# Two transformer blocks on one core: the even attention with the difference heads' pairs first, index weights beside the latents, router logits by expert

## The edit

The router's logits are summed with experts on the partitions and tokens on the columns, the bias is added there by VectorE, and two transposes bring them back; the tokens' first transposes run in between. The marker matmul behind the expert pass goes, and VectorE waits on the last combine. The eight columns of index weights are loaded and multiplied beside the latent columns (kind "W") and not in two passes of their own. sum_third, turn_row, copy_row and take_third of the even stage move back by one step each. In the even attention the difference heads' pairs come first; their squares are summed into four groups of 32 partitions, so that variance, root and reciprocal work on 256 columns in place of 1,024, inside the loop over pairs; after it the reciprocals are spread by four matmuls and multiplied in. The index mask is added to the maps of two heads at a time in the first four turns of the loop.

```diff
-            group("even", w[:, 512:a], "T", hT, ckv_tok)
+            group("even", w[:, 512:a], "W", hT, ckv_tok, beside=w[:, kk:b])
             group("even", w[:, a:i], "F", hT, qidx)
-            group("even", w[:, i:b], "I", hT, None)
+            group("even", w[:, i:kk], "I", hT, None)
...
+        diff_std = view(SM_END + DIFF_HEADS * T, T)
...
+        PAIR_ORDER = {"even": [4, 5, 6, 7, 0, 1, 2, 3], "odd": list(range(PAIRS_OF))}
...
-                    sp.dma_start(slot[:, 0:nk, 64:64 + cols], w).then_inc(w_loaded[n % 3], 16)
+                    sp.dma_start(slot[:, 0:nk, 64:128], w).then_inc(w_loaded[n % 3], 16)
+                elif g["kind"] == "W":
+                    sp.dma_start(slot[:, 0:nk, 0:cols], w).then_inc(w_loaded[n % 3], 16)
+                    sp.dma_start(slot[:, 0:nk, cols:cols + IDX_HEADS], g["beside"].rearrange("(k p) n -> p k n", p=P),
+                                 allow_slow_non_contiguous=True).then_inc(w_loaded[n % 3], 16)
...
+            sp.dma_start(route_b[0:GROUPS, :], I["moe_b_grp"][0].rearrange("(n a) -> n a", a=1)).then_inc(named("route_loaded"), 16)
+            sp.dma_start(route_b[GROUPS:ROUTES, :], I["moe_b_exp"][0].rearrange("(n a) -> n a", a=1)).then_inc(named("route_loaded"), 16)
...
+                elif g["kind"] == "W":
+                    step(act.activation(g["dst"], ps[:, b:b + 2, 0:cols], ACT.Copy))
+                    act.activation(widx[:, :, :], ps[:, b:b + 2, cols:cols + IDX_HEADS], ACT.Copy,
+                                   scale=IDX_HEADS ** -0.5).then_inc(proj_out, 1)
                 else:
-                    step(act.activation(kidx[:, :], ps[:, b, 0:T], ACT.Copy))
-                    act.activation(widx[:, :, :], ps[:, b + 1, 0:16].rearrange("p (t h) -> p t h", t=NT), ACT.Copy,
-                                   scale=IDX_HEADS ** -0.5).then_inc(proj_out, 1)
+                    act.activation(kidx[:, :], ps[:, b, 0:T], ACT.Copy).then_inc(proj_out, 1)
...
+                    if stage == "even" and i == PAIRS_OF - 1:
+                        act.wait_ge(named("pair_weighed"), DIFF_HEADS)
+                        act.activation(diff_sq.rearrange("p h t -> p (h t)"), ps[:, 2:4, :].rearrange("p b n -> p (b n)"),
+                                       ACT.Square).then_inc(named("diff_sq_done"), 1)
+                        act.wait_ge(named("subln_made"), 1)
+                        act.activation(oT[:, 4:8, :].rearrange("p h t -> p (h t)"), ps[:, 2:4, :].rearrange("p b n -> p (b n)"),
+                                       ACT.Copy, scale=subln_col[:, 0:1]).then_inc(named("diff_scaled"), 1)
+                    if stage == "even" and i == PAIRS_OF + 1:
+                        act.wait_ge(named("diff_var_done"), 1)
+                        act.activation(diff_std, diff_std, ACT.Sqrt).then_inc(named("diff_std_done"), 1)
+                    if i >= 3 and not is_diff(stage, order[i - 3]):
...
+            act.wait_ge(ada_sums, 7)
             softmax_attention("even")
 
-            act.wait_ge(named("pair_weighed"), PAIRS_OF)
-            act.wait_ge(ada_sums, 7)
-            act.activation(diff_sq.rearrange("p h t -> p (h t)"), ps[:, 2:4, :].rearrange("p b n -> p (b n)"),
-                           ACT.Square).then_inc(named("diff_sq_done"), 1)
-            act.wait_ge(named("diff_var_done"), 1)
-            act.activation(diff_std[:, :, :], diff_std[:, :, :], ACT.Sqrt).then_inc(named("diff_std_done"), 1)
...
+                elif g["kind"] in "TW":
+                    cols += IDX_HEADS if g["kind"] == "W" else 0
...
-                        pe.matmul(ps[:, b, 0:T], w[:, k, 0:P], src[:, k, :], start=(k == 0), stop=(k == nk - 1))
-                    for t in range(NT):
-                        for k in range(nk):
-                            last = pe.matmul(ps[:, b + 1, t * 8:(t + 1) * 8], src[:, k, t * P:(t + 1) * P], w[:, k, P:P + 8],
-                                             start=(k == 0), stop=(k == nk - 1))
+                        last = pe.matmul(ps[:, b, 0:T], w[:, k, 0:P], src[:, k, :], start=(k == 0), stop=(k == nk - 1))
...
-            pe.wait_ge(named("route_loaded"), 64)
-            for t in range(NT):
-                o = ps[:, 4, t * 64:t * 64 + GROUPS + EXPERTS]
-                for k in range(KC):
-                    pe.matmul(o, hT[:, k, t * P:(t + 1) * P], route_w[:, k, :], start=(k == 0), stop=False)
-                last = pe.matmul(o, ones[0:1, :], route_b[0:1, :], start=False, stop=True)
-            last.then_inc(named("logits_done"), 1)
-            for b in range(4):
+            def turn_tokens(b):
+
                 for k in range(4):
                     last = pe.transpose(ps[:, b, k * P:(k + 1) * P], hT[:, 4 * (b % 2) + k, (b // 2) * P:(b // 2 + 1) * P],
                                         ident[:, :])
                 last.then_inc(named("ht_psum"), 1)
+
+            transpose_norm("moe")
+            hT_made("moe")
+            pe.wait_ge(named("route_loaded"), 64)
+            for k in range(KC):
+                last = pe.matmul(ps[0:ROUTES, 4, 0:T], route_w[:, k, :], hT[:, k, :], start=(k == 0), stop=(k == KC - 1))
+            last.then_inc(named("logits_summed"), 1)
+            turn_tokens(0)
+            pe.wait_ge(named("logits_biased"), 1)
+            for t in range(NT):
+                last = pe.transpose(ps[:, 4, t * 64:t * 64 + ROUTES], logits_T[0:ROUTES, t * P:(t + 1) * P], ident[0:ROUTES, 0:ROUTES])
+            last.then_inc(named("logits_done"), 1)
+            for b in range(1, 4):
+                turn_tokens(b)
             make_row("moe", 6)
 
...
-            pe.matmul(ps[0:1, 4, 0:1], zeros[:, 0:1], ones[:, 0:1], start=True, stop=True).then_inc(named("moe_combined"), 1)
...
+                    if stage == "even" and i == PAIRS_OF:
+                        pe.wait_ge(named("diff_sq_done"), 1)
+                        for h in range(DIFF_HEADS):
+                            last = pe.matmul(ps[32 * h:32 * (h + 1), 7, 0:T], ones[:, 0:32], diff_sq[:, h, :], start=True, stop=True,
+                                             skip_group_check=True)
+                        last.then_inc(named("diff_summed"), 1)
                     if i >= 3:
                         weigh(i - 3)
...
-            sum_third(4)
             pe.wait_ge(proj_out, even[2][0] + 1)
             for i in range(4):
                 idx_scores(2 * i)
                 idx_scores(2 * i + 1)
                 project(*even[3 + i])
                 if i in (0, 2):
+                    sum_third(4 + i // 2)
+                if i in (1, 3):
                     turn_row(4 + i // 2)
-                if i in (1, 3):
-                    sum_third(5 + i // 2)
             pe.wait_ge(named("ckvT_ready"), 1)
             project(*even[7])
+            sum_third(6)
             project(*even[8])
             turn_row(6)
             pe.wait_ge(proj_out, even[8][0] + 1)
             pe.wait_ge(named("idx_relu_done"), IDX_HEADS)
             softmax_attention("even")
             make_row("even", 0)
-            pe.wait_ge(named("diff_sq_done"), 1)
-            for half in range(2):
-                last = pe.matmul(ps[:, 4 + half, :], ones[:, :], diff_sq[:, 2 * half:2 * half + 2, :].rearrange("p h t -> p (h t)"),
-                                 start=True, stop=True)
-            last.then_inc(named("diff_summed"), 1)
+            pe.wait_ge(named("diff_inv_made"), 1)
+            pe.wait_ge(named("diff_scaled"), 1)
+            for h in range(DIFF_HEADS):
+                last = pe.matmul(ps[:, 2 + h // 2, h % 2 * T:(h % 2 + 1) * T], ident[:, 32 * h:32 * h + 1].broadcast_to([P, P]),
+                                 diff_std, start=True, stop=True, skip_group_check=True)
+            last.then_inc(named("diff_spread"), 1)
             pe.wait_ge(named("diff_out"), 1)
...
                 moe_pass(p)
+                dve.wait_ge(named("comb_done"), p * EXPERTS + EXPERTS)
+                dve.memset(most[:, 7:8], 0.0)
 
             def moe_route():
+                dve.wait_ge(named("route_loaded"), 64)
+                dve.wait_ge(named("logits_summed"), 1)
+                dve.tensor_scalar(logits_T[0:ROUTES, :], ps[0:ROUTES, 4, 0:T], route_b[0:ROUTES, 0:1], None, ALU.add
+                                  ).then_inc(named("logits_biased"), 1)
                 step(dve.memset(grp_logit[:, :, :], LOWEST))
                 dve.wait_ge(named("logits_done"), 1)
...
-            dve.wait_ge(named("moe_combined"), 1)
+            dve.wait_ge(named("comb_done"), EXPERTS)
...
+                    if stage == "even" and i == PAIRS_OF:
+                        dve.wait_ge(named("diff_summed"), 1)
+                        dve.tensor_scalar(diff_std, ps[:, 7, 0:T], 0.5 / HEAD, EPS, ALU.mult, ALU.add).then_inc(named("diff_var_done"), 1)
                     if i >= 1:
                         normed(i - 1)
+                    if stage == "even" and i < DSA_HEADS // 2:
```

(100 more changed lines are left out.)

## The computation

```python
# first block: hierarchical mixture of experts; x (256 tokens, 1024), 4 groups of 8 experts
#   logits of groups = h @ moe_w_grp + moe_b_grp;  logits of experts = h @ moe_w_exp + moe_b_exp
#   best group, two best experts in it; y = sum of gate * expert(h)
# second block, layer 0:
def even_mixer(h, w_in, w_out, kv_norm, w_uk, w_uv, lam_vec, subln_g, rel_bias, lam_init):
    q_a, ckv, q_i, k_i, w_i, q_b, k_b, v_b = split_cols(h @ w_in, EVEN_SIZES)
    ckv = rmsnorm(ckv, kv_norm)
    w_i = w_i * (IDX_HEADS ** -0.5)
    # 8 heads; each query sees the 64 keys with the highest index score
    o_a = dsa_attention(q_a, ckv, q_i, k_i, w_i, w_uk, w_uv, rel_bias[:, :A_HEADS])
    lam = jnp.exp(jnp.sum(lv[0] * lv[1])) - jnp.exp(jnp.sum(lv[2] * lv[3])) + lam_init
    # 4 heads; in it: a = probs(q1, k1) - lam * probs(q2, k2);  o = rmsnorm(a @ v, subln_g) * (1 - lam_init)
    o_b = diff_attention(...)
    return jnp.concatenate([o_a, o_b], axis=-1) @ w_out
```

## The kernel as it stood

| | |
|---|---|
| median of 3 runs | 2480.36 us (2479.7 to 2483.38) |
| profiled execution: its time, its span | 2479.74 us, 2477.9 us |
| TensorE, VectorE, ScalarE, GpSimd busy | 77%, 55%, 13%, 22% |
| mean granted clock of TensorE | 0.929 of full |

### Its profile

The page is one execution under the profiler, slowest core; times in us unless marked ns, Lnnn a source line. Parts: engine busy times, 40 slices in busy tenths (PEclk is TensorE's granted clock), DMA queues, the critical chain, the costliest instruction groups (busy, mean ns, idle before and its releaser), DMA issues. The chain is left out here.

```text
span 2477.9 us, 24089 instructions
## 1 busy us (share of the span) xinstructions
PE 1919.7 (77%) x8926; PEld 1027.1 (41%) x8926; DVE 1354.5 (55%) x3221; ACT 323.3 (13%) x795; POOL 552.8 (22%) x563
## 2 busy tenths in 40 slices
PE   6998666666589688977777777788889877777776
PEld 4666333333266464532222222374565322232222
DVE  2623000010167537767877786555177788678765
ACT  1052000000111321000000000203211100000000
POOL 1000000000000004344343433100034434444432
PEclk9998888888789799999999999999999999999999
DMA  9987999999698039999999999693289999999997
GB/s 381 409 259 289 428 428 431 430 428 429 282 374 327 11 124 419 419 419 421 421 415 421 413 420 421 272 370 115 81 328 421 421 421 421 412 414 421 414 422 292
DMA packets 145523, 894.76 MB, mean 361 GB/s; under 512 B 17305, under 2 KB 29433, under 8 KB 62457
## 3 DMA queue, kind: packets, MB, share of 16 engines
q0 software_dynamic: 73728, 536.90, 52.3%
q1 hardware_dynamic: 71672, 356.25, 36.1%
HBM read 889.68 MB, written 3.42 MB: 360 GB/s over the span
## 5 line engine op out<-in xcount | busy, mean ns | idle before, releaser
L1427 PE MATMUL psum<-sb_area 128*128 128x512 f32 x2048 | 974.4, 619 | 286.3 <-DVE sb_area L1971 283.5
L1982 DVE CUSTOM_DVE_ANT_0 sb_area<-sb_area 128x1024 f32<-128x1024 f32 x512 | 627.2, 1225 | 305.3 <-DMA sb_area<-in_peer_uv,sb_peer_e 303.2
L686 POOL DMA_INDIRECT sb_area<-in_peer_uv,sb_peer_e x512 | 542.2, 1059 | 1123.0 <-PE psum L1427 721.7
L1427 PEld LDWEIGHTS psum<-sb_area 128*128 128x128 f32 x2048 | 382.6, 195 | 835.1 <-DVE sb_area L1971 454.1
L1171 PE MATMUL psum<-sb_area 128*32 128x256 f32 x2048 | 173.6, 514 | 134.4 <-DMA sb_area<-in_moe_w_gu 132.4
L987 PE MATMUL psum<-sb_area 128*128 128x256 f32 x1040 | 235.1, 388 | 5.1 <-ACT sb_area L730 3.5
L1626 DVE COPY sb_area<-psum 128x128 f32<-128x128 f32 x32 | 9.3, 292 | 397.0 <-PE psum L1181 397.0
L987 PEld LDWEIGHTS psum<-sb_area 128*128 128x128 f32 x1040 | 202.0, 195 | 39.1 <-issue 5.1
L943 ACT ACTIVATE sb_small<-sb_small 128x2 f32<-128x2 f32 x256 | 52.1, 204 | 1201.7 <-DVE sb_small L1982 1201.7
L1971 DVE SCALAR_TENSOR_TENSOR sb_area<-sb_ident,sb_small,sb_area 128x128 f32<-128x128 f32 x512 | 156.1, 346 | 44.9 <-ACT sb_small L943 40.4
L1171 PEld LDWEIGHTS psum<-sb_area 128*32 128x32 f32 x2048 | 83.5, 146 | 224.2 <-DMA sb_area<-in_moe_w_gu 145.9
(11 more groups left out here) (276 smaller groups left out, 1331.6 us busy)
## 6 DMA issues: line engine op xcount, KB each, us to landing
sb_area<-in_moe_w_gu SPq DMA_DIRECT2D x32, 4096.0 KB, 33.8
sb_area<-in_ada_w SPq DMA_DIRECT2D x72, 1024.0 KB, 12.9
sb_area<-in_moe_w_dn SPq DMA_DIRECT2D x32, 2048.0 KB, 24.4
sb_area<-in_peer_w_q SPq DMA_DIRECT2D x8, 2048.0 KB, 8.1
sb_area<-in_sb_w_in SPq DMA_DIRECT2D x6, 2048.0 KB, 21.7
sb_area<-in_odd_w_in SPq DMA_DIRECT2D x6, 2048.0 KB, 13.2
sb_area<-in_even_w_in SPq DMA_DIRECT2D x5, 2048.0 KB, 17.9
sb_area<-in_peer_uv,sb_peer_e POOLq DMA_INDIRECT x512, 13.0
```

The source lines that it names most:

```text
L686: pool.indirect_dma_start(uv_rows[s], None, rows, bass.IndirectOffsetOnAxis(ap=peer_e[:, m:m + 1], axis=0)).then_inc(named(f"uv_loaded{s}" ...
L1427: last = pe.matmul(ps[:, 4 + 2 * t + half, :], diag[:, s, :], uv_rows[s][:, D + half * HALF:D + (half + 1) * HALF], start=(k == 0), stop=( ...
L1982: dve.tensor_tensor_reduce(uv_rows[s][:, 0:D], uv_rows[s][:, 0:D], h_tok[:, m // P, :], 1.0, 0.0, ALU.mult, ALU.add, dots[:, m % BODY:m % ...
```

## Forecast, written ahead of the run

The prediction took the kernel as one chain of stages, gains arriving at the end unless a transfer sets the pace; 4 + 3.5 + 6 + 1.5 + 5 = 20 us gave 2460 us, 2453 to 2469 in 8 of 10 cases.

## Timing with the edit

Run time stayed within half a per cent, down by 0.17%.

| | before | after |
|---|---|---|
| median of 20 runs | 2480.34 us | 2475.73 us |
| profiled execution, span | 2477.9 us | 2471.1 us |

The ratio is 0.9983, 95% interval 0.9976 to 0.999: 4.6 us less, where 20 were forecast. The two experts' changes gave what was forecast; the even stage became longer. Timeline of the kernel after, the lines that answer to the earlier trace rows: the first use of the router logits, the first refill of expert weights, the end of the stage.

A forecast was written before the change was run, and what follows sets the result against it.

The forecast's parts named there:

- Experts: Expert stage: router logits by expert, 4 us, and an earlier end of the stage, 3.5 us; forecast 7.5 us gained.
- Router logits by expert: Router, between layer norm and first use of the logits: everything behind, first weight refill too, moves earlier; 4 us gained.
- the earlier end of the pass: End of the expert stage: waiting on the last combine ends VectorE's 7.21 us wait about 3.5 us earlier.
- TensorE's lead ahead of the search: Even stage before the top-k search: TensorE loses 3.63 us of products and a 6.82 us wait; 6 us counted.
- The mask: Even attention: the 3.35 us mask addition leaves the point ahead of first scores, partly fills VectorE's gaps; 1.5 us gained.
- The norm inside the loop and the tail: Even attention's end: tail about 9 us less, norm inside the attention holds up the last pair some 4; 5 us net.
- the way to a loss: Squares wait and root stall last pairs, narrow load late, TensorE clock low: 20 us given back, 2485 us; slower 0.02.
- The wait for the squares and the root: Even attention, part of the loss case: VectorE's wait for summed squares and ScalarE's root stall the last pairs; no separate size.
- The narrow load: Even stage, part of the loss case: the narrow 8-column load of index weights arrives late; no separate size.

## Looking back

### Why the change gained 4.6 us and not 20

**The main cause.** The measured gain is the expert stage's, and the even stage gives part of it back, mostly because the order of the modulation steps was changed. The expert stage's two changes alone, on the kernel before, took 2472.12 us against 2480.27; the whole change takes 2475.73. In the whole change VectorE took third 5 of the modulation (it adds the bias to the turned sum and so frees the sum's place) only behind its top-k search. TensorE, which must not overwrite that place, stood idle for 9.14 us during the search, and then did 2 us of sums and a 5.8 us projection while VectorE waited. The first pair of the attention began 10.1 us behind the search, where before it was 4.2 us. With that one line moved into the search it began 3.6 us behind it, the kernel took 2468.25 us in place of 2475.73, and the even stage 183.5 in place of 190.5 us. That shows the cause. The prediction had no term for this order at all; it looked at the wait that the new order removes (6.82 us on the sums of third 4) and not at where each step's own condition now ends last.

**Experts, forecast 7.5 us: right, measured 8.3.** Router logits by expert were to give 4 us and the earlier end of the pass 3.5. Measured from the mixer's residual addition, the last combine ended 4.5 us earlier (at 664.24 and 668.28 in the two traces), and VectorE's wait behind it was 3.44 us where it was 7.21. These two changes alone gained 8.2 us, so nothing else is needed to account for the stage. The expert weights stream without a gap, 428 GB/s from 225 to 650 us both before and after, so that a first refill issued 4.9 us earlier arrives as an earlier end.

**TensorE's lead ahead of the search, forecast 6 us: wrong, 0.** TensorE was indeed 9.6 us earlier at its fourth projection, though hardly from the index weights: their separate products of 3.63 us are gone, but the product that now carries them took 10.43 in place of 7.17 us. It came from the wait that fell away. But the search starts when the last ada_w piece is in, and that is paced by transfers: 404 GB/s over the same 87 us before and after, with the DMA engines busy all the time (share 1.03). With half of each piece loaded the search started 19.2 us earlier. The prediction named this pace and then counted 6 us past it, for which it gave no row. By the Trainium skill, page "DMA: Bandwidth & Descriptors", section "Where 436 GB/s comes from", the ports of SBUF take at most 435 GB/s; the 404 here, and 428 in the expert stage, lie below that, which agrees.

**The mask, forecast 1.5 us gained: wrong, a loss.** The place ahead of the first scores was worth something. In the kernel before, the scores were ready 1.9 us ahead of the first addition, so at most some 1.8 us could be gained there (an estimate from these rows). With third 5 taken in the search, where TensorE's turn and scores took longer (1.11 and 1.06 us, before 0.66 and 0.60), putting the one instruction of 3.35 us back delayed the first addition by 0.6 us. What the prediction had wrong is that the four smaller additions would fill gaps: in the loop, VectorE is what sets the pace of the first four pairs, 4.36 us apart with the 0.95 us addition and 3.50 us without. With the additions taken out of the loop, and one instruction put where VectorE waits anyway, the attention was 2.8 us shorter and the whole took 2473.56 us in place of 2475.73.

**The norm inside the loop and the tail, forecast 5 us net: measured 5.0, in part by luck.** Both of its terms were too large. Between the last weighing and the output projection 14.0 us became 6.5: 7.4 us gained, not 9, as TensorE's 16 instructions for the gate row took 3.57 us and not 2.15, and the four new products 1.89. The attention became 5.2 us longer; 2.8 of them are the masks', and the 2.4 left, in place of the 4 that were forecast, go with the norm and the pairs' new order: VectorE waits 3.11 us for the summed squares, and ScalarE loads the root's table (1.28 us) ahead of a pair's copy. That split rests on the traces and on the run without the masks in the loop, no run had the norm alone. The output projection gained 1.6 us more, which was not forecast: its first residual addition came 8.0 us behind its start, before 9.6, with TensorE idle 1.31 us ahead of it and not 10.31, and a granted clock of 1.00 in its first 12 us and not 0.86. By the Trainium skill, page "VectorE: DVE Perf Modes", section "First, the fixed hardware budget", a reciprocal is an iterated division with a repeat count of 8; here 1,024 columns took 6.55 us and 256 took 1.75, against 1.22 for a product of 1,024, which agrees with several passes for each element.

**What was named as the way to a loss.** The wait for the squares and the root did stall the last pairs, within the 2.4 us above. The narrow load was not late: the product that needs it waited for ScalarE, 1.59 us, and for no transfer. TensorE's granted clock in the first 22 us of the attention was 0.57, before 0.64; what that cost was not isolated.

**The sum.** The even stage was to gain 12.5 us and lost 2.3, 14.8 us short. The order of the modulation steps is 6.5 of them (10.1 against 3.6 us behind the search), the lead that was not there 6.2, the masks 3.7 (1.5 forecast, 0.6 gained and 2.8 lost), and the output projection gave 1.6 back. With 8.3 us gained in the expert stage that makes 6.0 in the two traces, where the medians differ by 4.6. The stages behind, which the change does not touch, took 1616.3 us before and 1615.0 after, and between 1615.0 and 1619.3 in the seven traces, so a difference of 1 or 2 us between traces and medians says nothing.

### What to carry to other kernels

When steps of a side task are moved, write down for each what it waits for on every engine, and see whether one of them now stands behind the longest uninterrupted piece of work; a 0.17 us instruction behind a 14 us search held up the whole stage by 7 us here. An engine that runs ahead gains nothing where the DMA engines are already busy all the time, so ask for the rate of that very stretch first. An addition that looks exposed may in part stand in a wait that would be there without it, and cutting it up can put it into a loop whose pace its engine sets.

### What the runs showed of the hardware that was not expected

The product of 264 columns took 10.43 us for 32 instructions where 256 columns had taken 7.17. The eight columns explain 3% of it: with half of each ada_w piece loaded the same 32 took 7.39 us, at a granted clock of 1.00. In the changed kernel the granted clock of TensorE was 0.71 over these 10 us, before the change it had been 1.00 over the 7.17 us, and with third 5 moved, which leaves this stretch as it is, the same 32 took 8.83 us at 0.83. The clock rose at another moment in each of these executions. Windows after the change:

```profile
680.00:682.00 2.00, 0.48 (x1) 0.48 (x2) 0.47 (x2) 1.47 (x4) 0.00 (x0) 0.50 1.10 366
682.00:692.00 10.00, 10.00 (x33) 8.02 (x33) 1.29 (x1) 0.01 (x1) 0.00 (x0) 0.71 1.15 341
692.00:706.00 14.00, 14.00 (x66) 12.34 (x65) 11.12 (x9) 2.08 (x8) 0.00 (x0) 1.00 1.01 408
```

The granted clock is at 0.50, the lower level of 1.2 GHz, behind the idle time of the residual and norm, and reaches 1.00, which is 2.4 GHz, only in the third window. No cost of it is seen here: the transfers set the pace, and TensorE waited 2.88 us for weights further on.
